# Where the shared expert's down product stands: behind the third pair of expert turns, or behind the last

## The edit

The product of the shared expert goes from the third pair of turns to behind the last one; ScalarE's and VectorE's copies of it and the start of the sum (`begin_sum`) go with it. Its PSUM banks are taken at the end, so the next layer's condition product takes banks 4 and 5. The load of chunk 3, which overwrites the shared expert's down weights, now waits for the product and is issued behind the sixth of the eight read-backs.

```diff
--- before.py
+++ after.py
@@ -65,7 +65,6 @@
 SPILL = S * TOPK // (CAP + 1)
 SPILL_COLS = 32
 AHEAD = 4
-SHARED_AT = 2
 LAG = 2
 PAIRS = STATIC + SPILL_COLS // 2
 TURN_COLS = E + SPILL_COLS
@@ -382,12 +381,6 @@
             for b in range(2, AHEAD):
                 banks.take(("row", b), 2 + b % 2)
             for b in range(PAIRS):
-                if b == SHARED_AT + 1:
-                    for n in (2, 3):
-                        banks.take(("y", n), n)
-                if b == SHARED_AT + 3:
-                    for n in (0, 1):
-                        banks.take(("y", n), n)
                 banks.take(("up", b), 4)
                 banks.take(("hidT", b), 5)
                 for h in range(2):
@@ -396,9 +389,11 @@
                     banks.take(("row", b + AHEAD), 2 + (b + AHEAD) % 2)
                 for n in range(2):
                     banks.take(("down", b, n), 6 + n)
+            for n in range(4):
+                banks.take(("y", n), n)
             if l == 0:
-                banks.take(("ada rows", 1), 2)
-                banks.take(("ada cols", 1), 3)
+                banks.take(("ada rows", 1), 4)
+                banks.take(("ada cols", 1), 5)
             return banks
 
         layer_banks = [plan(l) for l in range(DEPTH)]
@@ -607,14 +602,15 @@
                 banks.read(sp, ("up", PAIRS - 2))
                 for n in (1, 2):
                     ahead(n)
-                banks.read(sp, ("pick", PAIRS - 1, 1))
-                ahead(3)
                 banks.read(sp, ("up", PAIRS - 1))
                 ahead(0)
                 sp.wait_ge(y_room, 1)
                 y_of = a["y_rows"].rearrange("(m p k) c -> p m (k c)", m=MT, k=TOPK)
                 for i in range(MT * TOPK // 2):
                     m, k = i % 2, i // 2 * 2
+                    if i == len(y_back):
+                        banks.read(sp, ("y", 3))
+                        ahead(3)
                     if i >= len(y_back):
                         sp.wait_ge(y_summed, i - len(y_back) + 1)
                     sp.dma_start(y_back[i % len(y_back)], y_of[:, m, k * D:(k + 2) * D]).then_inc(y_landed[i], 16)
@@ -1120,8 +1116,7 @@
                         pick(b + 2)
                     if b + AHEAD < PAIRS:
                         find_rows(b + AHEAD)
-                    if b == SHARED_AT:
-                        shared_down()
+                shared_down()
                 if l + 1 < DEPTH:
                     early_ada(l + 1)
                 leave(pe, l)
@@ -1228,9 +1223,8 @@
                         f(silu_t, ps[:, 0:FF], ACT.Silu).then_inc(silu_ready, 1)
                     if b + 2 < PAIRS:
                         take_picked(b + 2)
-                    if b == SHARED_AT:
-                        for m in range(MT):
-                            take(("y", 2 * m), y_sum[:, m, 0:512], lambda ps: ps[:, :])
+                for m in range(MT):
+                    take(("y", 2 * m), y_sum[:, m, 0:512], lambda ps: ps[:, :])
                 roots(4, MT)
                 if l + 1 < DEPTH:
                     take(("ada rows", l + 1), ada_rows, lambda ps: ps[:, :])
@@ -1641,13 +1635,11 @@
                         take_rows(b + AHEAD)
                     if b == 1:
                         weigh()
-                    if b == SHARED_AT:
-                        for m in range(MT):
-                            key = ("y", 2 * m + 1)
-                            ps = banks.read(dve, key)
-                            banks.free(v.tensor_copy(y_sum[:, m, 512:1024], ps[:, :]), key)
-                    if b == SHARED_AT + 1:
-                        begin_sum()
+                for m in range(MT):
+                    key = ("y", 2 * m + 1)
+                    ps = banks.read(dve, key)
+                    banks.free(v.tensor_copy(y_sum[:, m, 512:1024], ps[:, :]), key)
+                begin_sum()
                 for j in range(3):
                     dve.wait_ge(y_stored[j], l * per_slot + per_slot)
                 dve.nop().then_inc(y_room, 1)
```

## The program it belongs to

```python
def moe_ffn(h, ...):            # T = 256 tokens, 64 experts, 8 of them per token
    ...                         # route, sort the tokens by expert
    def run_block(args):
        e, toks, ws = args
        xb = x_pad[toks]
        hb = jax.nn.silu(xb @ w_gate[e]) * (xb @ w_up[e])
        return (hb @ w_down[e]) * ws[:, None]
    yb = lax.map(run_block, ...)
    routed = jax.ops.segment_sum(yb.reshape(P, D), tok_buf, num_segments=T + 1)[:T]
    shared = (jax.nn.silu(xt @ ws_gate) * (xt @ ws_up)) @ ws_down
    return (routed + shared).reshape(B, S, D)
```

## Where the time went without the edit

| what | value |
| --- | --- |
| time, median of 3 | 3354.37 us (3345.37 to 3355.22) |
| the profiled execution: its time, its span | 3338.52 us, 3336.7 us |
| TensorE matmul busy, share of the span | 3099.6 us, 93% |
| VectorE, ScalarE, GpSimd busy | 45%, 24%, 19% |
| expert matmuls, gate and up (L812) and down (L833) | 687.0 us and 346.2 us |
| HBM read, written | 988.60 MB, 53.48 MB |

### One profiled run, no edit

One profiled execution on the slowest core, in us unless ns is written; L12 is line 12 of the kernel. 1 busy time (PEld: TensorE's weight loads), 2 busy tenths in 40 slices (PEclk: granted clock), 3 DMA queues, 4 the chain that ended last, 5 costly groups with the idle time before them and its releaser, 6 DMA issues. The chain is left out here.

```text
span 3336.7 us, 51692 instructions
## 1 busy us (share of the span) xinstructions
PE 3099.6 (93%) x22119; PEld 2115.6 (63%) x22119; DVE 1492.4 (45%) x2425; ACT 802.2 (24%) x1130; POOL 636.2 (19%) x580
## 2 busy tenths in 40 slices
PE   7998999999699889999993999989998999989999
PEld 3765334333267544444332998788798998788798
DVE  1524333333444432333326556673554556673454
ACT  1211111111013011111112336421333335522232
POOL 3522233333165022333331000020000000020000
PEclk9999999999899899999997999999999999999999
DMA  8656999999876589999996642202555543202552
GB/s 298 241 212 268 391 387 388 385 386 375 331 255 242 197 347 390 388 380 382 385 381 237 207 159 98 101 3 103 189 190 171 190 164 120 76 28 77 181 186 89
DMA packets 305358, 799.19 MB, mean 240 GB/s; under 512 B 57038, under 2 KB 155876, under 8 KB 251244
## 3 DMA queue, kind: packets, MB, share of 16 engines
q1 hardware_dynamic: 245804, 727.16, 57.9%
q0 software_dynamic: 58784, 66.64, 6.0%
q10 hardware_dynamic: 544, 2.10, 0.2%
HBM read 988.60 MB, written 53.48 MB: 312 GB/s over the span
## 5 line engine op out<-in xcount | busy, mean ns | idle before, releaser
L812 PE MATMUL f_bank<-f_ringA,f_arena 128*64 128x512 f32 x3072 | 687.0, 600 | 14.7 <-DMA f_ringA<-in_w_up,f_chosen 13.8
L812 PEld LDWEIGHTS f_bank<-f_ringA,f_arena 128*64 128x64 f32 x3072 | 217.3, 138 | 404.2 <-issue 402.9
L2178 PE MATMUL s_bank<-s_hT_high_parts,s_ringA_parts 128*128 128x256 f32 x1344 | 380.3, 283 | 0.0
L2178 PE MATMUL s_bank<-s_hT_parts,s_highA_parts 128*128 128x256 f32 x1344 | 380.3, 283 | 0.0
L2178 PE MATMUL s_bank<-s_hT_high_parts,s_highA_parts 128*128 128x256 f32 x1344 | 380.2, 283 | 0.0
L833 PE MATMUL f_bank<-f_ringB,f_arena 128*64 128x512 f32 x1536 | 346.2, 592 | 2.1 <-DVE f_arena L1639 2.1
L1624 DVE TENSOR_TENSOR f_arena<-f_arena,f_bank 128x256 f32<-128x256 f32 x96 | 58.6, 610 | 593.9 <-ACT f_arena L1228 593.9
L1147 ACT ACTIVATE f_arena<-f_bank 128x512 f32<-128x512 f32 (+1 forms) x266 | 144.1, 583 | 530.7 <-PE f_bank L793 371.6
L2178 PEld LDWEIGHTS s_bank<-s_hT_high_parts,s_highA_parts 128*128 128x128 f32 x1344 | 258.0, 192 | 1.4
L2178 PEld LDWEIGHTS s_bank<-s_hT_parts,s_highA_parts 128*128 128x128 f32 x1344 | 257.9, 192 | 1.4
L2178 PEld LDWEIGHTS s_bank<-s_hT_high_parts,s_ringA_parts 128*128 128x128 f32 x1344 | 257.9, 192 | 0.0
(11 more groups left out here) (417 smaller groups left out, 5086.4 us busy)
## 6 DMA issues: line engine op xcount, KB each, us to landing
f_ringA<-in_w_gate SPq DMA_DIRECT2D x128, 1024.0 KB, 8.2
f_ringA<-in_w_up SPq DMA_DIRECT2D x128, 1024.0 KB, 10.9
f_ringB<-in_w_down SPq DMA_DIRECT2D x128, 1024.0 KB, 11.3
s_ringA<-in_ffn_in SPq DMA_DIRECT2D x88, 1024.0 KB, 7.7
f_ringA<-in_w_ada SPq DMA_DIRECT2D x46, 1024.0 KB, 7.8
s_arena<-in_ffn_out SPq DMA_DIRECT2D x44, 1024.0 KB, 6.4
s_ringA<-in_w_in SPq DMA_DIRECT2D x40, 1024.0 KB, 6.4
f_ringA<-in_w_in SPq DMA_DIRECT2D x28, 1024.0 KB, 11.4
```

Of the source, the lines that this page charges most:

```text
L812: last = mm(ps[j * CAP:(j + 1) * CAP, :].rearrange("p (h c) -> p h c", h=2), picked[:, b % 2, k, j * CAP:(j + 1) * CAP], gu[j][:, :, k, :] ...
L2178: last = mm(ps[:, t * S:(t + 1) * S], parts_of(wx[:, k, cs_]), parts_of(hx[:, k, :]), start=(k == 0 and x == 0), stop=(k == DT - 1 and x = ...
```

## Timing with the edit

Run time went up by 0.55%.

The changed kernel takes 3370.09 us (median; 3366.95 to 3370.92) against 3350.60 us before in the same comparison: ratio 1.0055, 95% interval 1.0044 to 1.0067. It is 19.5 us slower. The profiled execution spans 3365.1 us, that of before 3336.7 us.

What follows compares the result with a forecast made beforehand. It took TensorE and full DMA engines to bound the turns, the last scatter's wait and VectorE's sum the tails. Terms 6.6 + 8.4 + 3 - 7 = 11 us slower gave 3365 us, 3353 to 3378 in 8 cases of 10.

Steps and rivals of the forecast that it cites:

- The tail: End of each layer: the read-back signal, behind product, copy and passes, comes 6.6 us late in the first, 8.4 in the second.
- The estimate of 6 us for the last copy and four passes: VectorE's work behind the product in the tail, taken at 1.34 us a pass: about 6 us before the read-back signal.
- The moved 2 MB chunk: First layer's tail: 5 us of DMA ahead of the last two read-backs, mostly hidden by VectorE's sixteen passes; 3 us counted.
- the gain in the turns: Expert turns without the 7.11 us product: 3.5 us kept in each layer, 7 us in all, the wait for weights growing.
- strongest way to the other side: Sixth pair's weights land earlier by the whole product, fetched earlier: gives back 14.2 us, ends at 3355 us, no slower.
- The sum: Whole kernel: late signals 6.6 and 8.4 us, plus 3 for the chunk, minus 7 from the turns: 11 us slower.

## Review

### Why the prediction was right, and where its sum was not

**The main cause.** The kernel became 19.5 us slower because the shared expert's product went from a place where it cost nothing to one where it delays the end of each layer. The expert turns of a layer (from the first pair's gate and up matmul to the last down product) took as long as before, within 0.8 us; the tails (from there to the first transposition of the next stage) grew by 10.5 and 8.1 us. In the tail, VectorE gave the signal for reading back the expert results only behind the product, its copies and four passes: 11.8 us after its last gating (the product of the last expert rows with the gate), where the landing of the scatters had allowed 5.6 and 3.8 us. With the signal alone put ahead of that work, the tails shrank by 8.0 and 5.0 us and the kernel took 3355.4 us; 4.9 us in each layer are the earlier start of the sum, and the other 3 us in the first layer are a wait for the moved chunk that this start hides.

**The tail.** The prediction put the signal 6.6 and 8.4 us later in the two layers, behind the product and the work on it; it came 6.2 and 8.1 us later. The estimate of 6 us for the last copy and four passes was a little high: from 880.74 to 886.1 they took 5.4 us, a pass 1.18 us instead of the sum's 1.34. This part was right, in mechanism and size.

**The moved 2 MB chunk.** A chunk of the next layer's weights is loaded ahead of the last two read-backs now. The prediction said that the sum's passes hide most of its 5 us and still counted 3 us, so 2 us hidden. VectorE waited 4.27 us for it, and 0.50 us more inside its sum that do not come from it; with an answer of the first read-back that was 0.2 us quicker, the first layer's tail grew by 10.5 - 6.2 = 4.3 us besides the late signal. The passes can hide little: they need 2.75 us for a block of 1 MB and the queues at 419 GB/s 2.5 us, which over the six blocks ahead of the chunk is a lead of 1.5 us (an estimate). Loading the chunk in the gap ahead of the read-backs took 2.9 us of the tail away. Loading it late in the kernel before, the product left in its place, lengthened that tail by 2.3 us: 5.3 us of waiting, and 2.7 us won. For these 2.7 us the last scatters landed 3.14 us behind the gating instead of 5.62, and the first read-back came 0.2 us quicker.

**The step that failed** is the gain in the turns: the prediction kept half of the product, 3.5 us in each layer. The turns became 0.1 us shorter in the first layer and 0.8 us longer in the second, which is no change within the 1.6 us by which that stage differs between kernels with the same turns. In the first layer the fourth pair got a new wait of 4.72 us for weights, with its matmuls at 9.28 instead of 7.09 us behind it; together that is the product's 7 us, and the sixth pair started 69.6 us after the first, as before (69.5). The DMA share was 1.01 to 1.02 in that stretch: the queues set when those weights are there, and TensorE could only arrive earlier and wait. In the second layer the sixth pair did start 3.2 us sooner (71.5 us behind the first instead of 74.7) and the seventh 0.9 us sooner, but the eighth 1.4 us later: four new waits for weights, of 0.97 to 4.52 us, took the gain back. The prediction saw the full queues and the wait, and still halved the loss instead of taking it whole. Its strongest way to the other side, weights that land earlier because they are asked for earlier, did not occur in the first layer, and in the second it was used up by the eighth pair.

That the product is free in the first pairs and not elsewhere is shown by the kernel before with the product behind the 21st pair: its tails did not change, its turns grew by 5.9 and 7.4 us, and it took 3366.3 us against 3349.9. Up to the 20th pair, with the product already out of the third, it had won 1.3 us in the first layer and nothing in the second. At the 21st pair no matmul waited for weights, so there TensorE sets the pace and the product costs what it takes; at the third pair it was held for nothing.

**The sum.** Measured 6.2 + 8.1 + 4.3 + 0.7 = 19.3 us by stages and 19.5 us by the medians, against 11 us forecast. 7.7 us of the gap is the gain in the turns that was not there, 1.3 us the chunk; the signal came 0.7 us less late. The forecast of 3365 us looks nearer to the measured 3370 us than the sum was: 3.8 us of the nearness are luck, because the kernel before took 3350.6 us in this comparison and 3354.4 us when the forecast was made.

### What to carry to other kernels

A stretch in which an engine looks busy but in which the transfers are the limit can hold other work for nothing, as the third pair held 7 us in each layer: before moving work out of it, look for the next wait on a transfer behind it, and if the DMA share there is 1, count on no gain. Before moving work into a tail because one engine idles there, follow the signals of every engine that has to handle its result: here TensorE was idle for the 7 us, but VectorE's signal for the read-back stood behind them in program order, and putting that one signal ahead of the work gave back 13 of the 18.6 us that the tails had grown by. A load that is moved delays those that now come after it: 2 MB ahead of the last two read-backs made VectorE wait 4.3 us, and with them out of the way of the last scatters the sum could start 2.7 us sooner.

### What the runs showed of the hardware

With one core at work, the DMA engines of the kernel before moved 415 to 419 GB/s in each 10 us window from 310 to 370 us, at a share of 1.01 to 1.02, most of it weights from HBM, and 382 GB/s on average over the first layer's turns. The Trainium skill, "DMA: Bandwidth & Descriptors", section "Where 436 GB/s comes from", gives 435 GB/s as the ceiling of the ports into SBUF and about 358 GB/s per core, a stack's rate over two cores, as the HBM's side, which it says binds; this case's windows agree with the first and lie above the second.

A wait of 4 to 6 us on the way cost TensorE more than the wait: behind the waits of 3.83 to 5.83 us shown here the next 32 matmuls took 8.46 to 10.05 us instead of 7.09 us, at a mean granted clock of about 0.7 (0.74 from 330 to 340 us in the changed kernel).

The last scatters of the first layer landed 5.62 us behind the last gating with 8 MB of loads issued ahead of them and 3.14 us with 6 MB, in two kernels that differ in the place of one 2 MB load alone.
